# A fused RG-LRU and HGRN2 block on eight cores: the forget-gate stage reordered, the output weights' low parts given to one engine

**Profiler page.** One profiled execution on the slowest core, in us unless ns is written; L12 is line 12 of the kernel. 1 busy time (PEld: TensorE's weight loads), 2 busy tenths in 40 slices (PEclk: granted clock), 3 DMA queues, 4 the chain that ended last, 5 costly groups with the idle time before them and its releaser, 6 DMA issues.

```text
span 457.4 us, 5768 instructions; the slowest of 8 cores (451.9 to 457.4 us)
## 1 busy us (share of the span) xinstructions
PE 423.4 (93%) x2436; PEld 371.5 (81%) x2436; DVE 253.4 (55%) x222; ACT 245.1 (54%) x224; POOL 201.2 (44%) x110
## 2 busy tenths in 40 slices
PE   4999979997999699999979999999999999995895
PEld 3787868885788599988969988999888999994684
DVE  0698886479269737406634114511254176899952
ACT  1884427964692687379366215714256554667131
POOL 2204376484558446954645540434505223009600
PEclk9989998999899899999989999999999999999898
DMA  6952221202302030430201450220502205927001
GB/s 121 289 192 92 92 93 29 111 1 92 139 0 92 26 113 1 165 112 1 92 1 14 171 185 0 92 94 2 181 2 93 92 1 182 285 109 252 1 0 46
DMA packets 7608, 41.83 MB, mean 91 GB/s; under 512 B 1184, under 2 KB 1696, under 8 KB 4128
## 3 DMA queue, kind: packets, MB, share of 16 engines
q1 hardware_dynamic: 7440, 41.47, 27.3%
q10 hardware_dynamic: 144, 0.00, 0.0%
HBM read 40.95 MB, written 0.52 MB: 91 GB/s over the span
## 4 chain that ended last, share of the span: by engine, by line
PE 50%; DVE 22%; ACT 13%; issue 8%; DMA 3%; POOL 2%; SPq 1%; DVEq 0%; ACTq 0%; POOLq 0%
PE prod L1210 17%; PE prod L1200 12%; PE mix L1252 8%; DVE HS L816 6%; PE mix L1210 5%; DVE XC L800 4%; PE prod L1392 4%; DMA I<-xT 3%; DVE WOl L1103 2%; PE mix L1277 2%; DVE HS L911 2%; POOL I L419 2%; ACT R L536 1%; ACT mix L538 1%; ACT hi L506 1%
## 5 line engine op out<-in xcount | busy, mean ns | idle before, releaser
L379 POOL TENSOR_TENSOR lo<-raw,hi 128x2048 fp32r<-128x2048 f32 x14 | 66.9, 4783 | 82.2 <-ACT hi L506 82.2
L1200 PE MATMUL prod<-xh,hi 128*128 128x512 f32 x208 | 81.5, 392 | 0.0
L1200 PE MATMUL prod<-xh,lo 128*128 128x512 f32 x208 | 81.2, 390 | 0.0
L1200 PE MATMUL prod<-xl,hi 128*128 128x512 f32 x208 | 81.2, 390 | 0.0
L1210 PE MATMUL prod<-hi,xh 128*128 128x256 f32 x256 | 73.8, 288 | 0.0
L1210 PE MATMUL prod<-hi,xl 128*128 128x256 f32 x256 | 72.9, 285 | 0.0
L1210 PE MATMUL prod<-lo,xh 128*128 128x256 f32 x256 | 72.8, 284 | 0.0
L506 ACT ACTIVATE hi<-raw 128x2048 fp32r<-128x2048 f32 x23 | 43.8, 1905 | 31.5 <-PE prod L1210 16.9
L1210 PEld LDWEIGHTS prod<-hi,xh 128*128 128x128 f32 x256 | 49.7, 194 | 0.1
L1210 PEld LDWEIGHTS prod<-hi,xl 128*128 128x128 f32 x256 | 49.7, 194 | 0.0
L1210 PEld LDWEIGHTS prod<-lo,xh 128*128 128x128 f32 x256 | 49.6, 194 | 0.0
(11 more groups left out here) (222 smaller groups left out, 878.7 us busy)
## 6 DMA issues: line engine op xcount, KB each, us to landing
raw<-pairs SPq DMA_DIRECT2D x23, 1024.0 KB, 5.0
WO<-w_out SPq DMA_DIRECT2D x4, 2048.0 KB, 10.6
raw<-gates SPq DMA_DIRECT2D x4, 512.0 KB, 5.8
XC<-xT SPq DMA_DIRECT2D x3, 512.0 KB, 13.3
I<-xT SPq DMA_DIRECT2D x2, 512.0 KB, 11.1
raw<-pairs SPq DMA_DIRECT2D x2, 256.0 KB, 9.4
R<-xT SPq DMA_DIRECT2D x2, 256.0 KB, 9.7
R<-xT SPq DMA_DIRECT2D x1, 512.0 KB, 10.5
```

The source lines that it names most:

```text
L379: TT(lo[s][:], pair_view(raw[e % RAWS]), hi[s][:], ALU.subtract).then_inc(w_low_pool, 1)
L1200: ins = M(bank(g)[:, half * HALF:(half + 1) * HALF], w[:, i % 2, k], u[:, half, k], start=(first and k == 0), stop=(last and k == KD - 1))
```

**Old kernel.**

| | before |
|---|---|
| median of 3 runs | 459.44 us |
| profiled execution, span of core 7 | 459.17 us, 457.4 us |
| spans of the 8 cores | 451.9 to 457.4 us |
| mean granted TensorE clock of the cores | 0.964 to 0.981 |
| PE, PE weight load busy | 423.4 us (93%), 371.5 us (81%) |
| DVE, ACT, POOL busy | 253.4, 245.1, 201.2 us |
| chain that ended last | PE 50%, DVE 22%, ACT 13%, no visible cause 8% |

**Reference program.**

```python
u = rmsnorm(x, pre_norm_w)
p = u @ w_in                                   # 1024 x 6144
lru_x, lru_gate, q, f_raw, v, hgrn_gate = split(p)
xc = causal_depthwise_conv(lru_x)              # 4 taps
r, i = sigmoid(xc @ w_a + b_a), sigmoid(xc @ w_x + b_x)   # block diagonal
h = scan(h_t = a_t h_(t-1) + sqrt(1 - a_t^2) * i * xc),  a = exp(-8 r softplus(-lam))
y_lru = h * silu(lru_gate)
f = lb + (1 - lb) * sigmoid(f_raw)             # forget gate; keys are 1 - f
o = gated linear attention(silu(q), 1 - f, v, log f)      # per head, state 128 x 128
y_hgrn = rmsnorm(o) * silu(hgrn_gate)
out = x + rmsnorm(concat(y_lru, y_hgrn) @ w_out) * post_norm_w
```

**Change tried.** Three things are changed. First, in the forget-gate stage DVE runs `suffix_sums(0)`, `keys(0)` and `decayed_keys(0)` ahead of the last LRU scan. ACT takes the logarithm of head 0 right behind its sigmoid; the weights' high part (entry 15) and the queries' sigmoid come behind the logarithm, and the copy to `QO` comes behind `keys_by_token(1)`, ahead of the high part of entry 17. PE runs `keys_t(0)` where it ran the queries' transposition, which moves behind `state(1)`. Second, the low parts of WO[3] and WO[2] leave POOL, and DVE does all three in six halves. Third, `quarter(10)` moves ahead of `keys_t(6)` on PE, and DVE reads it out ahead of `suffix_sums(7)`.

```diff
 (POOL)
                 pool.memset(S[:], 0.0).then_inc(scores_zeroed, 1)
-                for n, i in enumerate((3, 2)):
-                    pool.wait_ge(wout_high, n + 1)
-                    TT(WOl[i][:], WO[i][:], WOh[i][:], ALU.subtract).then_inc(wout_low_pool, 1)
 (ACT)
                     forget_gate(2 * p)
-                    if p == 0:
-                        high_part()
-                        gate_sigmoid(0)
                     table(LOG_EXP)
                     log_f(2 * p)
-                    if p == 3:
+                    if p in (0, 3):
                         high_part()
                     hist_decay(2 * p)
                     table(SIGMOID)
+                    if p == 0:
+                        gate_sigmoid(0)
                     forget_gate(2 * p + 1)
-                    if p == 0:
-                        act.wait_ge(gate_transposed, 1)
-                        A(QO[:], mix[0][:], ACT.Copy).then_inc(queries_ready, 1)
-                    else:
+                    if p:
                         high_part()
                     keys_by_token(2 * p)
...
                         high_part()
                         keys_by_token(2 * p + 1)
                     if p == 0:
+                        act.wait_ge(gate_transposed, 1)
+                        A(QO[:], mix[0][:], ACT.Copy).then_inc(queries_ready, 1)
                         high_part()
 (DVE)
                 lru_scan(2 * NB - 2)
+                suffix_sums(0)
+                keys(0)
+                decayed_keys(0)
                 lru_scan(2 * NB - 1)
...
                     if p == 3:
                         low_part(ENTRY["q", 11])
+                        quarter(10)
                     suffix_sums(2 * p + 1)
...
-                quarter(10)
                 diff(2)
...
+                def low_out(i, half):
+                    dve.wait_ge(wout_high, 4 - i)
+                    k = slice(2 * half, 2 * half + 2)
+                    TT(WOl[i][:, k], WO[i][:, k], WOh[i][:, k], ALU.subtract).then_inc(wout_low, 1)
+
+                low_out(3, 0)
                 last_state(6)
                 scores(4)
                 last_state(7)
-                low_out(0)
+                low_out(3, 1)
+                low_out(2, 0)
+                low_out(2, 1)
                 dve.wait_ge(o2_high, 1)
                 TT(o2l[:], o2s[:], o2h[:], ALU.subtract).then_inc(o2_low, 1)
-                low_out(1)
+                low_out(1, 0)
+                low_out(1, 1)
 (PE)
                 values(2, [0])
-                transposed(GT[0], (gate_silu_ready, 1), (factor_squared, KD))
-                values(2, [1])
-                keys_t(0, (queries_ready, 1))
-                values(2, [2, 3])
+                keys_t(0, (factor_squared, KD))
+                values(2, [1, 2, 3])
                 state(0, st0, (quarter_read, 4))
                 keys_t(1, (keys_by_token_ready, 1))
                 values(3)
                 state(1, st0, (state_read, 1))
+                transposed(GT[0], (gate_silu_ready, 1), (keys_by_token_ready, 2))
                 quarter(5)
                 slab("F", 2)
...
-                keys_t(2, (keys_by_token_ready, 2))
+                keys_t(2, (queries_ready, 1))
...
                 values(6, [0, 1])
+                quarter(10)
                 keys_t(6, (keys_by_token_ready, 6))
                 values(6, [2, 3])
-                quarter(10)
                 keys_t(7, (keys_by_token_ready, 7))
...
-                pe.wait_ge(wout_low_pool, 1)
+                pe.wait_ge(wout_low, 2)
...
-                            pe.wait_ge(*((wout_low_dve, 2) if m // 4 == 3 else (wout_low_pool, 2)))
+                            pe.wait_ge(wout_low, 2 * (m // 4))
```

More of the change, by code:

```diff
@@ L250, in build @@
         y_hgrn_ready, y_hgrn_high, y_hgrn_low = sems("y_hgrn_ready y_hgrn_high y_hgrn_low")
-        wout_high, wout_low_pool, wout_low_dve, out_done = sems("wout_high wout_low_pool wout_low_dve out_done")
+        wout_high, wout_low, out_done = sems("wout_high wout_low out_done")
         out_squared, out_eps_added, out_log, out_rstd_ready = sems("out_squared out_eps_added out_log out_rstd_ready")
@@ L980, in _ @@
                         state(4)
-                    suffix_sums(2 * p)
-                    keys(2 * p)
-                    decayed_keys(2 * p)
+                    if p:
+                        suffix_sums(2 * p)
+                        keys(2 * p)
+                        decayed_keys(2 * p)
                     if p == 1:
```

**After the run.** The kernel now needs 1.3% less time.

The changed kernel takes 452.93 us (median of 4 runs, 452.63 to 454.6), beside 459.35 us before: a ratio of 0.9868, with a 95% interval of 0.9843 to 0.9893. That is 6.4 us faster; 5.4 had been forecast. On another chip, later, it took 452.61 us beside 457.63 (0.9885, 0.9852 to 0.9918), 5.2 us by the ratio.

The account below looks back on a forecast made before the run. PE, busy nearly the whole span, was taken as the bound, so edits count where it waits. Opening +1.5, quarter 10 +1.3 and low parts -8.1 sum to -5.3 us from 459.17; forecast 454.0 us, range 450.5 to 457.2.

Parts of the forecast that it names:

- the clock behind the wait: Opening: behind PE's new 5.0 us wait ahead of head 2's slab the clock is low, costing 1.6 us.
- Rival A's second half: Last pass: the 2.0 us wait at `keys_t(7)` drops the clock, +1.5, 455.6 us; chance 0.17 with the first half.
- just in time: Output: `o2l` is done at 427.2 us, for `mean_squares` at 427.5.
- The cover that I called thin: Output: the normalisation's first half is ready at 433.9 us, PE wants it at 434.1; cover 0.2 us.
- The three mechanisms: Opening's new wait with low clock +1.5; last pass's delayed key copy +1.3; output freed from POOL's subtractions -8.1 us.
- rival C: Output: DVE becomes the bound, by slower halves or a late last high part; 2.8 us given back, 456.8; chance 0.12.
- the dearer half: Output: each half of the low parts on DVE takes 2.8 us instead of 2.28.
- the late last high part: Output: the last high part comes some 3 us late, as WO[1] is loaded only behind the last values product.
- D: Output: DVE's subtraction runs at POOL's rate, so six halves are 13.2 us later, 467 us; chance 0.05.
- E: Opening: DVE gets the shared pair first, entry 15's low part is late, PE waits 3.6 us; 459.4; chance 0.04.
- B's mechanism: Opening: the chain from `QO` to the low part doesn't hold PE, -5.1 instead of +1.5, 447.4 us; chance 0.08.
- a rule on instructions with two SBUF inputs: Opening: two-SBUF-input DVE instructions and SBUF-reading GpSimd ones exclude each other, so POOL holds `keys(0)` to about 224.7 us.

Follow-up runs that it names:

- experiment 3: The kernel before with only quarter 10 moved ahead of `keys_t(6)`: ratio 1.0045 (1.0024 to 1.0066), 2.1 us slower.
- experiment 4: The changed kernel with entry 17's high part ahead of the copy to `QO` in ACT's list: 445.06 us, ratio 0.9698.

**Why the prediction was right.**

**The opening.** PE has no wait at `keys_t(0)`, and waits 4.72 us ahead of head 2's slab (5.0 forecast). PE's timeline before:
```profile
261.55 0.40 PE L1200 MATMUL prod<-xh,hi 128*128 128x512 f32 x1
```
From head 0's scaling to the slab's start were 49.85 us (209.86 to 259.71 on core 5), and before 50.0 (211.55 to 261.55 on core 7; the 261.72 of the prediction comes from the chain of waits, whose starts lie 0.2 later), as forecast within 0.1. `keys(0)` waited for POOL's subtraction and took 5.15 us; it had slack. The mis-sized term is the clock behind the wait: 1.6 us were forecast. The products stood 0.43 us apart instead of 0.23 until 265.3, 13 of them, 2.6 us. Between these two cores the edit costs 2.5, and 2.0 by the medians over the cores, instead of 1.5: core 7 of the kernel before waited only 3.31 us for `QO`, six of the other cores 3.6.

**Quarter 10.** The copy, the decayed keys and DVE's whole list came as late as said (the wait 1.90 us, 2.0 forecast). It cost +1.7 instead of +1.3. Counted from head 7's scaling, the first level started 1.2 us later (21.84 before, 23.06 now) where the working has 0.9, the second 1.6 later (26.77 and 28.34), and the levels' end 1.6 (37.12 and 38.75). So the missing 0.3 is there by the first level; quarter 11 ended 0.7 later instead of 0.5. Rival A's second half, that this wait drops the clock, came true on three of eight cores of the changed kernel, four in its repeat and four in experiment 3, where it cost 0.6 us on top and not 1.5.

**The low parts.** -8.4 against -8.1: `outputs` started directly behind the products ahead of it, and `mean_squares` directly behind the ten records. What was called "just in time" there was: `o2l` was ready 0.05 us ahead, and in the repeat two cores waited 0.48 and 0.58 us for it. The cover that I called thin held, by 0.6: the last half ended at 431.9, ACT's `o2h` at 433.87, and PE wanted it at 434.45.

**The sum.** -4.7 by stages, -5.3 forecast, and -5.2 and -6.1 by the ratios. The three mechanisms held, but for the clock in the last pass; that the total came so near the first measurement is in part luck, since terms that were too small by 0.9 us on the slow side were partly met by 0.3 on the other and by scatter ahead of the stage, and the profile of before had a late start. Of rival C, the dearer half falls with the 2.2 to 2.3 us per half, beside ACT's roundings and the landing of WO[1]; the late last high part did happen, on two cores of the repeat, and cost 0.8 us there. D falls with the same rows; E falls with POOL's early low part. B's mechanism did not happen, but experiment 4 shows what it was worth: 7.2 us with the clock, where the prediction gave it 6.6. One reason that the prediction gives doesn't fit its case: it explains `keys(0)` by a rule on instructions with two SBUF inputs, but the instruction held there is a `tensor_scalar` with one input tensor.

**What to carry to other kernels.**

When a step is moved forward, look at what stands behind it in the same engine's list: here the moved wait took the weights' high part with it, and the next stage paid all that the first had gained. A shared subtraction is worth splitting between GpSimd and VectorE only where VectorE has nothing to do in the meantime that GpSimd's subtraction holds up; here these were subtractions with two SBUF inputs (`Hl`, 8.96 us instead of 0.69) and the `tensor_scalar` of the keys (5.15 us instead of 0.75). To free an engine one product early, place the filler behind the link that others wait for, not ahead of it.

**What was not expected of the hardware.**

The wait of 4.72 us cost 2.6 us of low clock behind it (13 products of 512 columns at a granted clock of 0.50), one of 3.31 us in the kernel before 1.75; and the one of 5.48 us ahead of `outputs` only 1.5 (5.06 us from its start to the ten records before, 3.57 now); the length of the wait alone doesn't tell the price. A wait of 1.9 us dropped the clock to the lower level on three cores of an execution (0.50 to 0.55 over 2 us) and left it at 1.00 on the other five. And the VectorE instruction that was then held had its record begin 0.05 us ahead of GpSimd's, here (218.17 and 218.22) as in the earlier trace rows; the start in a record does not tell which of the two goes first.
